# Norms by token tile at the borders of stages, and the next retention head's first projections inside the current one

### Which function is being tuned?

```
x += mixer(rms_norm(x, ln_mix[i]))
x += square(relu(rms_norm(x, ln_mlp[i]) @ w1)) @ w2

retention, per head h of 4 (key width 256, value width 512), chunks of 128 tokens:
  q, k = rotate(...), rotate(...) / 16
  o = ((q k^T) * decay) v + (q * q_decay) S
  S = chunk_decay * S + (k * k_decay)^T v
  o = rms(o) * silu(g);   y += o @ w_out[h]
```

### What does the change do?

The five tiles of a norm no longer go together ahead of the stage. The squares are written into the tile's own place in `hTm` (which now serves retention too), the root has two buffers, and each engine's program places a tile's square, sums, root and scaling. The three fences around MLP 0, retention and MLP 1 are gone, but for the one after attention; single waits stand for them. In particular:

- **Into MLP 0**: the sums of tiles 0 and 1, then up(0) by tiles, with the sums of tiles 2, 3 and 4 between them.
- **Out of MLP 0**: down(7) by tiles in the order 4, 0, 1, 2, 3, with retention's norm beside it; tile 3's sums follow head 0's first projections, and VectorE scales tiles 2 and 3 in head 0.
- **Between heads**: the narrow tile of the next head is projected and rotated in steps 12 and 14, its tile 0 too; `Wqk` and `RT` are asked for in step 11, `Wor` after step 0's norm.
- **Into MLP 1**: squares and sums of tiles 0, 1 and 2 in head 3 from step 14 on, with the table load ahead of them; those of tiles 3 and 4 between the tiles of up(0).
- **Out of MLP 1**: down(7) by tiles 0 to 4, and the output's chunks of a tile after the next tile's products, in four banks in place of eight.
- The memory of the stages is laid out anew, so that retention's first weights and constants load during MLP 0.

```diff
+ORDER = {0: (0, 1, 2, 3, 4), 1: (4, 0, 1, 2, 3), 2: (0, 1, 2, 3, 4)}
+def up_order(fg):
+    if fg == 0:
+        return [(fg, ffc, ti) for ti in range(5) for ffc in range(4)]
+    return [(fg, ffc, ti) for ffc in range(4) for ti in range(5)]
+def down_order(l, fg):
+    if fg == 7:
+        return [(fg, oc, ti) for ti in ORDER[l + 1] for oc in range(8)]
+    return [(fg, oc, ti) for oc in range(8) for ti in range(5)]
...
+def rms_root_act(k, r, ti, bank):
...
+    act.wait_ge(*R.rms_ps(ti))
+    if i >= 2:
+        act.wait_ge(*R.rms_h(ORDER[r][i - 2], 7))
...
+def mlp0_pe(k):
+    rms_pe(k, 0, 0, 7)
+    rms_pe(k, 0, 1, 7)
+    for ti in range(5):
+        mlp_up_pe(k, 0, up_tile(ti))
+        if ti + 2 < 5:
+            rms_pe(k, 0, ti + 2, 7)
+    mlp_middle_pe(k, 0)
+    mlp_down_pe(k, 0, down_tile(4))
+    mlp_down_pe(k, 0, down_tile(0))
+    pe.wait_ge(*E.u_r(0, 7, 3, 4))
+    rms_pe(k, 1, 4, 0)
+    mlp_down_pe(k, 0, down_tile(1))
+    rms_pe(k, 1, 0, 1)
+    mlp_down_pe(k, 0, down_tile(2))
+    rms_pe(k, 1, 1, 0)
+    mlp_down_pe(k, 0, down_tile(3))
+    rms_pe(k, 1, 2, 1)
...
+def mlp0_dve(k):
...
+    mlp_add_dve(k, 0, down_tile(4))
+    mlp_add_dve(k, 0, down_tile(0))
+    rms_scale_dve(k, 1, 4)
+    mlp_add_dve(k, 0, down_tile(1))
+    rms_scale_dve(k, 1, 0)
+    mlp_add_dve(k, 0, down_tile(2))
+    mlp_add_dve(k, 0, down_tile(3))
+    rms_scale_dve(k, 1, 1)
...
+def mlp1_pe(k):
+    mlp_up_pe(k, 1, up_tile(0))
+    k.nc.tensor.wait_ge(*k.E.r_res(3, S_TILE, 7))
+    rms_pe(k, 2, 3, 7)
+    mlp_up_pe(k, 1, up_tile(1))
+    rms_pe(k, 2, 4, 7)
+    for ti in range(2, 5):
+        mlp_up_pe(k, 1, up_tile(ti))
+    mlp_middle_pe(k, 1)
+    mlp_down_pe(k, 1, down_tile(0))
+    k.nc.tensor.wait_ge(*k.E.u_r(1, 7, 3, 4))
+    for ti in range(1, 5):
+        mlp_down_pe(k, 1, down_tile(ti))
+        out_pe(k, ti - 1)
+    out_pe(k, 4)
...
 def ret_pool(k):
...
-            if s == 13 and h < 3:
+            if s == 11 and h < 3:
                 g.wait_ge(*E.r_qk(h, 3, 1))
                 load_qk(h + 1)
             norm(h, s)
+            if h and s == 0:
+                g.wait_ge(*E.r_op(h - 1, S_TILE, 7))
+                load_o(h)
...
 def ret_pe(k):
...
             out_chunk(h, s)
             state(h, s)
+            if h == 3 and s == 15:
+                pe.wait_ge(*E.r_gt(3, 15))
+                rms_pe(k, 2, 0, 0)
+            if h < 3 and s in (12, 14):
+                qkproj(h + 1, S_TILE, s // 2 - 6)
...
             if cc in (0, 2) and ti < 3:
                 qkproj(h, ti + 1, cc // 2)
+            elif cc in (0, 2) and h < 3:
+                qkproj(h + 1, 0, cc // 2)
...
+            if h == 3 and s == 15:
+                rms_pe(k, 2, 1, 1)
             og_T(h, s)
-        if h < 3:
-            project_first(h + 1)
...
 def ret_act(k):
...
+            if h == 3 and s == 15:
+                act.wait_ge(*E.r_so(3, 3))
+                rms_root_act(k, 2, 0, 0)
+                rms_square_act(k, 2, 1)
...
             og_evac(h, s)
+            if h == 3 and s == 14:
+                act.preload_act_table_set("natural_log_exp_and_others")
+                act.wait_ge(*E.r_res(3, 0, 7))
+                rms_square_act(k, 2, 0)
...
 def ret_dve(k):
...
         prepare(h, 0)
+        if h == 0:
+            rms_scale_dve(k, 1, 2)
...
+            if h == 0 and s == 0:
+                rms_scale_dve(k, 1, 3)
-        if h < 3:
-            rotate_first(h + 1)
+        if h == 3:
+            rms_scale_dve(k, 2, 0)
         add(h, 3, range(8), 6)
+        if h == 3:
+            rms_scale_dve(k, 2, 1)
         gate(h, S_CHUNK)
```

More of the change, by code:

```diff
@@ new lines, in mlp_relu_act @@
+def mlp_relu_act(k, l, keys):
+    act, E = k.nc.scalar, k.E
+    for fg, ffc, ti in keys:
+        u, n = UP.index((fg, ffc, ti)), TT[ti][1]
+        act.wait_ge(*E.u_ps(l, fg, ffc, ti))
+        if u >= 2:
+            act.wait_ge(*E.u_sq(l, *UP[u - 2]))
+        elif u == 0 and l:
+            act.wait_ge(*E.r_res(3, S_TILE, 7))
+            for s in range(3):
+                act.wait_ge(*E.st_out[s].last())
+            act.wait_ge(*E.rp_out.last())
+        act.activation(out=k.R[u % 2][:, 0:n], in_=k.ps[u % 4][:, 0:n], func=AF.Relu).then_inc(*E.u_r.up(l, fg, ffc, ti))
@@ new lines, in mlp1_dve @@
+def mlp1_dve(k):
+    v, E = k.nc.vector, k.E
+    for s in range(3):
+        v.wait_ge(*E.st_out[s].last())
+    v.wait_ge(*E.rp_out.last())
+    mlp_square_dve(k, 1, up_tile(0))
+    rms_scale_dve(k, 2, 3)
+    mlp_square_dve(k, 1, up_tile(1))
+    rms_scale_dve(k, 2, 4)
+    for ti in range(2, 5):
+        mlp_square_dve(k, 1, up_tile(ti))
+    mlp_middle_dve(k, 1)
+    mlp_add_dve(k, 1, down_tile(0))
+    for ti in range(1, 5):
+        mlp_add_dve(k, 1, down_tile(ti))
+        out_dve(k, ti - 1)
+    out_dve(k, 4)
```

462 lines of the change are left out of this document (258 added, 204 removed).

### What did one profiled run look like?

How to read it: one execution, slowest core, us unless ns; L and a number is a source line. 1 busy time by engine, 2 the same in 40 slices (tenths; PEclk the granted TensorE clock), 3 DMA queues, 4 the chain that set the end, 5 groups by cost and what they waited for, 6 DMA issues and landing times.

```text
span 3216.4 us, 48456 instructions; the slowest of 8 cores (3192.4 to 3216.4 us)
## 1 busy us (share of the span) xinstructions
PE 2539.4 (79%) x14326; PEld 1159.4 (36%) x14326; DVE 1696.4 (53%) x3135; ACT 1241.7 (39%) x2180; POOL 522.8 (16%) x1161
## 2 busy tenths in 40 slices
...
GB/s 128 63 30 29 1 1 1 1 1 1 1 1 56 56 128 171 128 34 50 30 28 13 42 81 114 138 105 125 105 118 139 98 113 98 21 46 27 40 1 108
DMA packets 111082, 198.64 MB, mean 62 GB/s; under 512 B 9488, under 2 KB 51152, under 8 KB 106704
## 3 DMA queue, kind: packets, MB, share of 16 engines
q0 software_dynamic: 57040, 94.15, 18.6%
...
## 4 chain that ended last, share of the span: by engine, by line
PE 57%; DVE 14%; issue 10%; ACT 7%; DMA 7%; POOL 4%; DVEq 1%; ACTq 0%; POOLq 0%; SPq 0%
PE ps L1353 14%; PE ps L1368 14%; PE ps L1644 5%; DMA KB<-cache_k,IDX 4%; PE ps L1630 3%; PE ps L1736 3%; DVE maskb L843 3%; PE ps L970 2%; DVE QK L1887 1%; DVE t L1884 1%; PE ps L1311 1%; POOL mid_o L939 1%; PE ps L687 1%; PE ps L287 1%; DVE t L1885 1%
## 5 line engine op out<-in xcount | busy, mean ns | idle before, releaser
L1353 PE MATMUL ps<-hTm,W 128*128 128x512 bf16 (+1 forms) x2560 | 462.1, 343 | 0.0
L1368 PE MATMUL ps<-U,W 128*128 128x512 bf16 (+1 forms) x2560 | 459.3, 342 | 0.0
L1412 DVE TENSOR_TENSOR xT<-xT,ps 128x512 f32<-128x512 f32 (+1 forms) x640 | 368.3, 593 | 85.8 <-PE ps L1368 66.3
L1389 ACT ACTIVATE R<-ps 128x512 bf16<-128x512 f32 (+1 forms) x320 | 160.0, 521 | 634.2 <-PE ps L1353 631.7
L843 DVE TENSOR_SCALAR_CACHE_REDUCE maskb<-acc,mid_o 128x512 bf16<-128x512 f32 (+6 forms) x168 | 259.7, 1546 | 138.7 <-POOL mid_o L939 128.1
L1353 PEld LDWEIGHTS ps<-hTm,W 128*128 128x128 bf16 x2560 | 217.0, 98 | 243.8 <-issue 3.9
L1368 PEld LDWEIGHTS ps<-U,W 128*128 128x128 bf16 x2560 | 216.2, 98 | 241.7
L1402 DVE TENSOR_TENSOR U<-R 128x512 bf16<-128x512 bf16 (+1 forms) x320 | 115.3, 377 | 337.0 <-ACT R L1389 337.0
L687 PE MATMUL ps<-pT,Vall 128*128 128x512 bf16 x272 | 124.2, 457 | 202.7 <-ACT pT L760 194.0
L775 ACT ACTIVATE maskb<-acc,mid_e 128x384 bf16<-128x384 f32 (+6 forms) x168 | 210.6, 1254 | 96.3 <-POOL mid_e L924 68.6
L760 ACT ACTIVATE pT<-ps 128x512 bf16<-128x512 f32 x272 | 155.5, 587 | 93.2 <-PE ps L680 91.5
...
## 6 DMA issues: line engine op xcount, KB each, us to landing
...
W<-w_mlp_in POOLq DMA_DIRECT2D x16, 1024.0 KB, 13.5
W<-w_mlp_out POOLq DMA_DIRECT2D x16, 1024.0 KB, 9.9
...
```

Source lines behind the costliest of these rows:

```text
L1353: last = pe.matmul(k.ps[u % 4][:, 0:n], lhsT=k.W1[fg % 3][:, kc, ffc * 128:(ffc + 1) * 128], rhs=k.hTm[:, kc, t0:t0 + n], start=(kc == 0), ...
L1368: last = pe.matmul(k.ps[4 + u % 4][:, 0:n], lhsT=k.W2[fg % 3][:, c, oc * 128:(oc + 1) * 128], rhs=k.U[fg % 2][:, c, t0:t0 + n], start=(c = ...
L1389: act.activation(out=k.R[u % 2][:, 0:n], in_=k.ps[u % 4][:, 0:n], func=AF.Relu).then_inc(*E.u_r.up(l, fg, ffc, ti))
L1412: v.tensor_tensor(out=k.xT[:, oc, t0:t0 + n], in0=k.xT[:, oc, t0:t0 + n], in1=k.ps[4 + u % 4][:, 0:n], op=ALU.add).then_inc(*E.y_res.up(l, ...
```

### How fast was the old version?

| what | value |
|---|---|
| median of 3 runs | 3211.84 us (3210.46 to 3212.94) |
| profiled execution, its own time | 3217.43 us |
| its slowest core's span (core 1) | 3216.4 us |
| spans of the 8 cores | 3192.4 to 3216.4 us |
| granted TensorE clock, mean of the cores | 0.859 to 0.867 of full |
| busy on core 1: PE, DVE, ACT, POOL | 2539.4, 1696.4, 1241.7, 522.8 us |
| chain that ended last | PE 57%, DVE 14%, issue 10%, ACT 7%, DMA 7%, POOL 4% |

### What happened to the run time?

The edit saved 2.5% of the run time.

The changed kernel takes 3128.55 us (median of 4 runs, 3127.74 to 3130.55), the kernel before 3211.15 beside it: a ratio of 0.9746, 95% interval 0.9729 to 0.9762. The gain is 82.6 us where 91.4 was forecast; the time lies in the range. The slowest core is now core 4; its rows follow. Here are its stretches (start:end, length, busy time and instructions of PE, PEld, DVE, ACT, POOL, then TensorE's granted clock, DMA share, GB/s).

A forecast was written before the change was run, and what follows sets the result against it. TensorE fills the MLP blocks, so only borders can be shortened: 17.5 + 23.5 + 21.6 + 18.6 + 10.2 = 91.4 us off the 3211.84 median gives 3120.4 us; range 3101 to 3148.

The forecast's parts named there:

- Border 1: Attention to first MLP: products alternate with the remaining norm sums, so up(0) ends at 1382.5 instead of 1400.0; gain 17.5 us.
- Border 2: First MLP to retention, timed from the last down block's start (D): head 0's first rotation ends 31.9 us earlier, at D + 59.5.
- it loses 4.3 us: First MLP's last down block: TensorE, only four banks ahead, loses 4.3 us while VectorE scales tile 0 between adds.
- Two postponed scalings: Head 0 of retention: scaling tiles 2 and 3 there costs 8.4 us, with 2.4 us of the first hidden, none of the second.
- Heads: Three borders between heads: 10.8 us less each, minus 3.6 us each of transfer waits; gain 21.6 us.
- Border 6: Retention to second MLP: head 3's last product moves to 2700.1, up(0) then takes 33 us; gain 18.6, bounds 13 and 22.
- The end: From the second MLP's last down block's start (F): output leaves between tiles, ending at F + 54.7; gain 10.2, bounds 4 and 14.
- four copies that wait for stores, some 6: Last down block of the second MLP: per tile, VectorE's eight adds and four output copies waiting for stores take some 6 us.
- (a): Rival at the heads: next head's projections wait for late Wqk and state loads stall, heads give nothing; 3142 us, chance 0.14.
- (b): Rival at the heads: the burst of transfers hides wholly, 10.8 us more gain, 3110 us; chance 0.09.
- (c): Rival in re-ordered down and up blocks: clock stays at 1.2 GHz, 28.56 us more per block; slower, 3235 us, chance 0.03.
- (d): Rival: VectorE's scalings between adds and copies hold TensorE at every border, halving all gains but the heads'; 3155 us, chance 0.05.

### Why was the prediction right, and where it was not?

**Border 1** (17.5, measured 17.1): right in mechanism and size. Up(0) ended at 1408.24 - 28.56 = 1379.7 on core 4, 48.5 behind its first square; the forecast had 1382.5 - 1333.6 = 48.9. Spreading is the cause.

**Border 2** (31.9, measured 28.6): the step that failed is "it loses 4.3 us". The wait was 4.35, as worked out from four banks; but the products behind it ran at 1.2 GHz and lost 2.7 more. I had priced a restart only after long waits, at 2 us, which no row of before gave. TensorE was through the last sums at 1822.0 = D + 42.5, where D + 38.4 was forecast: 4.1 late, of which 2.7 are the slow products; most of the rest lies at the block's start, where tile 0's products begin at 1782.1 = D + 2.6, while the narrow tile in front of them should take 28.56 less 4 x 6.9 = 1.0. The last rotation ended at 1842.25 = D + 62.7 (59.5 forecast). Most of the 7.0 us (4.35 + 2.7) were avoidable: spread scalings gave back 6.1.

**Two postponed scalings** (8.4): a term sized too small. In the mean of the cores head 0's first state cast comes 13.2 us after the value cast, 7.9 before: nothing of the first scaling hides, where the forecast let 2.4 us hide. The second hides in part instead, so that the cast of step 1 is 8.2 late, about as priced; but at step 5 it is 10.0 (69.0 against 59.0), so 1.6 more than forecast.

**Heads** (21.6): undoing the part costs 22.7. The sum is right, its terms less so, and that they cancel is luck. From step 12's cast to the next value cast a border takes 62.7 us in the mean over heads and cores, where the forecast had 61.7, and 70.3 in the kernel before, not the 72.5 that I took for typical from one head of its slowest core. The 3.6 us of waits for transfers per border, my choice between 0 and 7.2, were near 0 on most cores. So a gain of 10.8 less 3.6 was forecast, and one of 7.7 less nothing came.

**Border 6** (18.6, measured 18.6). Timeline of the changed kernel, head 3's value cast, its last product and the start of up(1):

```profile
2443.26 0.58 ACT L1997 CAST VBS<-ps 64x512 bf16<-64x512 f32 x1 [9.48 <-PE ps L1830]
2634.67 0.67 PE L1922 MATMUL ps<-OGTS,Wor 128*128 128x64 bf16 x8 [0.24 <-DVE xT L2169]
2668.37 28.95 PE L1394 MATMUL ps<-hTm,W 128*128 128x64 bf16 x164 [0.19 <-ACT R L1430]
```

The last product ended 192.1 us behind the cast (2700.1 - 2507.4 = 192.7 forecast), and up(0) took 33.0 more, as forecast. No run takes this border apart, so its single terms are not shown.

**The end** (10.2, measured 6.0): the step that failed is "four copies that wait for stores, some 6". The waits of the copies were in it; that they hold back adds, and through them TensorE's narrow products (4.37) and its clock (0.78), was not. The narrow adds ended at F + 46.1, not 43. Four buffers gave 8.4.

**Rivals.** (a) is real in kind, but in the changed kernel's profiles on two cores in eight at most, for 0.3 to 3.9 us, below the 5 that the forecast named as proof against it. (b) happened for the state loads' wait and did not bring 3110, since the borders gained less than taken. (c) is out: 0.92 and 1.00 where it wanted 0.5. The Trainium skill's page TensorE: Matmul & The Clock Gate, section "A second HAM failure mode: psum-queue depth-cycling", expects the clock to fall and recover again and again under frequent small pauses; within the re-ordered blocks that is seen at two places with waits of 4.4 us, not in the blocks at large. Whole blocks at 1.2 GHz, as the prediction put it, is more than that rule says. (d) was in the right place, VectorE's work between adds, but at two places, not at every border.

**The sign of the clock.** The prediction named a clock below 0.95 in the last down or the first up block as proof against it. Core 4 from tile 0's first product of MLP 0 to the end of up(0), from D to tile 3's first product, and over up(0) of MLP 1:

```profile
1346.75:1379.70 32.95, 32.43 (x182) 15.39 (x185) 23.87 (x48) 20.74 (x28) 0.00 (x0) 1.00 0.86 136
1779.50:1813.20 33.70, 28.25 (x154) 12.98 (x156) 24.94 (x51) 9.56 (x7) 0.00 (x0) 0.90 0.09 28
2635.30:2668.40 33.10, 32.24 (x168) 14.90 (x171) 18.81 (x42) 11.65 (x23) 4.04 (x5) 0.93 0.98 149
```

So the sign came, with 0.90, where border 2 missed. The 0.93 is the restart that border 6 had in its sum: 0.07 of 33.1 us, some 2.3 where 2 was taken. By its own sign the forecast of border 2 is refuted, while the time of the whole lies in the range.
